# Recurrent layer: the second direction's product of gate and rate factors on GpSimd instead of VectorE

### What does this kernel compute?

```python
def coeffs(xb, d):                       # d = 0 forward, 1 backward
    r  = sigmoid(xb @ w_a[d] + b_a[d])   # blocks of 256 channels
    ig = sigmoid(xb @ w_x[d] + b_x[d])
    log_a = -8.0 * r * softplus(-lam[d])
    a = exp(log_a)
    u = sqrt(-expm1(2.0 * log_a)) * (ig * xb)
    return a, u
h[t] = a[t] * h[t-1] + u[t]              # for d = 1 from the last token to the first
y = ((h_forward + h_backward) * silu(g)) @ w_out
```

### Which lines change?

`gate_u` of direction 1 leaves VectorE's program and becomes `pool_u` in GpSimd's, as the last item of GpSimd's round. VectorE keeps the product of direction 0, now ahead of `gate_v` of direction 1. The operation, its operands and its semaphore count are the same; `pool_u` also waits for the product of direction 0, so that `r_u` counts in order.

```diff
+        def pool_u(e, c):
+            i = 2 * c + 1
+            e.wait_ge(r_w, i + 1)
+            e.wait_ge(r_v, i + 1)
+            e.wait_ge(r_u, i)
+            e.tensor_tensor(out=RG[i % 4], in0=RG[i % 4], in1=RT[i % 2], op=ALU.mult).then_inc(r_u, 1)
...
                 if c + 2 < NCT:
                     cast_x(e, c + 2)
+                if c < NCT:
+                    pool_u(e, c)
...
-        def gate_u(e, c, d):
-            i = 2 * c + d
+        def gate_u(e, c):
+            i = 2 * c
             e.wait_ge(r_w, i + 1)
             e.wait_ge(r_v, i + 1)
             e.tensor_tensor(out=RG[i % 4], in0=RG[i % 4], in1=RT[i % 2], op=ALU.mult).then_inc(r_u, 1)
...
                     gate_w(e, c, 1)
-                    for d in range(2):
-                        gate_v(e, c, d)
-                        gate_u(e, c, d)
+                    gate_v(e, c, 0)
+                    gate_u(e, c)
+                    gate_v(e, c, 1)
```

### Where does the old version spend its time?

One profiled execution on the slowest core, in us unless ns is written; L12 is line 12 of the kernel. 1 busy time (PEld: TensorE's weight loads), 2 busy tenths in 40 slices (PEclk: granted clock), 3 DMA queues, 4 the chain that ended last, 5 costly groups with the idle time before them and its releaser, 6 DMA issues.

```text
span 1837.0 us, 35370 instructions; the slowest of 8 cores (1827.2 to 1837.0 us)
## 1 busy us (share of the span) xinstructions
PE 1586.0 (86%) x10464; PEld 852.7 (46%) x10464; DVE 1520.2 (83%) x1956; ACT 1276.3 (69%) x1795; POOL 561.4 (31%) x744
## 2 busy tenths in 40 slices
PE   1799999999999999999988998887777777757987
PEld 0366556666566665566655444333233232322433
DVE  2776887988789888888877765499999999997986
ACT  2766667766678667777765333699999999998522
POOL 1034443445334444443442000032342342332000
PEclk9699999999999999999997998999999999988989
DMA  9522154431346323443238553224334334336256
GB/s 207 128 33 45 32 78 66 74 55 32 62 66 92 41 41 56 60 66 55 37 119 192 161 201 123 29 42 67 47 57 63 48 59 61 48 57 196 65 152 198
DMA packets 161778, 152.15 MB, mean 83 GB/s; under 512 B 100772, under 2 KB 133668, under 8 KB 159798
## 3 DMA queue, kind: packets, MB, share of 16 engines
q0 software_dynamic: 77216, 62.79, 24.6%
q1 hardware_dynamic: 81304, 78.69, 15.0%
q10 hardware_dynamic: 3072, 8.39, 1.5%
HBM read 164.20 MB, written 40.30 MB: 111 GB/s over the span
## 4 chain that ended last, share of the span: by engine, by line
PE 47%; DVE 17%; issue 16%; ACT 14%; POOLq 2%; POOL 2%; DMA 1%; DVEq 1%; ACTq 0%; SPq 0%
PE ps L809 21%; PE ps L732 6%; PE ps L684 5%; DVE arena L1859 4%; PE ps L832 3%; DVE arena L1853 3%; DVE arena L1825 3%; PE ps L1079 2%; ACT arena L1380 2%; ACT arena L1274 2%; ACT arena L1385 2%; POOLq L477 2%; ACT arena L1414 2%; DVE arena L1602 1%; PE ps L847 1%
## 5 line engine op out<-in xcount | busy, mean ns | idle before, releaser
L809 PE MATMUL ps<-arena 128*128 128x512 bf16 (+1 forms) x2560 | 537.0, 360 | 13.9 <-ACT arena L1228 5.4
L809 PEld LDWEIGHTS ps<-arena 128*128 128x128 bf16 x2560 | 241.0, 98 | 245.7 <-issue 32.3
L510 POOL TENSOR_SCALAR arena<-arena,small 128x512 f32<-128x512 f32 (+1 forms) x160 | 201.6, 1263 | 317.4 <-ACT arena L1236 316.5
L1079 PE MATMUL ps<-arena 128*128 128x512 bf16 (+1 forms) x640 | 179.5, 402 | 78.6 <-ACT arena L1380 63.2
L1380 ACT ACTIVATE arena<-ps,rgvh 128x512 f32<-128x512 f32 (+1 forms) x320 | 181.1, 655 | 25.1 <-DVE arena L1825 16.1
L1602 DVE SCALAR_TENSOR_TENSOR arena<-arena,small,ps 128x128 f32<-128x128 f32 x512 | 148.1, 339 | 20.7 <-ACT arena L1274 5.1
L585 POOL TENSOR_TENSOR arena<-arena 128x2048 f32<-128x2048 f32 x14 | 65.9, 4705 | 323.9 <-DVE arena L1835 323.9
L1021 PE MATMUL ps<-arena 128*128 128x512 bf16 (+1 forms) x640 | 132.7, 368 | 28.5 <-DVE arena L1786 25.5
L530 POOL TENSOR_SCALAR arena<-arena,small 128x128 bf16<-128x128 f32 x352 | 126.0, 375 | 99.2 <-DVE arena L1602 51.8
L1236 ACT ACTIVATE arena<-ps 128x512 f32<-128x512 f32 (+1 forms) x160 | 85.5, 554 | 100.4 <-PE ps L809 100.2
L1079 PEld LDWEIGHTS ps<-arena 128*128 128x128 bf16 x640 | 54.1, 104 | 202.9 <-issue 195.1
(11 more groups left out here) (175 smaller groups left out, 3237.8 us busy)
## 6 DMA issues: line engine op xcount, KB each, us to landing
arena<-hgw POOLq DMA_DIRECT2D x32, 512.0 KB, 9.9
arena<-adaw POOLq DMA_DIRECT2D x12, 1024.0 KB, 10.9
arena<-x SPq DMA_DIRECT2D x4, 2048.0 KB, 31.9
arena<-rgw POOLq DMA_DIRECT2D x32, 256.0 KB, 9.4
arena<-x SPq DMA_DIRECT2D x16, 512.0 KB, 6.0
x<-arena SPq DMA_DIRECT2D x16, 512.0 KB, 3.1
arena<-x SPq DMA_DIRECT2D x64, 128.0 KB, 3.7
out<-arena ACTq DMA_DIRECT2D x64, 128.0 KB, 2.4
```

Source lines behind the costliest of these rows:

```text
L510: e.tensor_scalar(out=sv, in0=sv, scalar1=c1v[:, h:h + 1], scalar2=c0v[:, h:h + 1], op0=ALU.mult, op1=ALU.add).then_inc(g_FR, 1)
L809: mm = e.matmul(pj_bank(h, t)[:, 0:sz], lhsT=wq[:, kc, i * 128:(i + 1) * 128], rhs=hT0[:, kc, s0:s0 + sz], start=(kc == 0), stop=(kc == 7))
L1079: mm = e.matmul(PU[u % 3][:, 0:sz], lhsT=axb[hh % 2][:, (axi * 2 + d) * 2 + ic, ao * 128:(ao + 1) * 128], rhs=xcb[hh % 2][:, ic, s0:s0 + s ...
```

### How fast was the old version?

| | |
|---|---|
| time, median of 3 | 1833.91 us (1833.02 to 1837.85) |
| profiled execution: span of the slowest core | 1837.0 us (cores 1827.2 to 1837.0) |
| busy over the span | PE 86%, VectorE (DVE) 83%, ScalarE (ACT) 69%, GpSimd (POOL) 31% |
| chain that ended last, by engine | PE 47%, DVE 17%, issue 16%, ACT 14% |
| recurrent layer's 16 rounds | about 1197 to 1735 us; starts of `gate_u` (L1865) 34.2 us apart |
| loads of `wx` and `wg` (arena<-rgw, 256 KB each) | 32, median 9.4 us from issue to landing |

### What was expected?

The prediction took VectorE to bound the recurrent layer. Exclusion at +2.75 us a round in some 15 of 16 rounds added 41 us and the late weight loads a little, for 1876 us, range 1850 to 1895.

### Did it help?

Slower: a run takes 3.2% more time than it did.

| | before | changed |
|---|---|---|
| time, median | 1833.5 us (1832.9 to 1837.9, 4 runs) | 1895.6 us (1884.1 to 1933.7, 4 runs) |
| ratio to the kernel before | | 1.0315 (95% interval 1.0247 to 1.0384) |
| span of the profiled execution | 1837.0 us | 1884.2 us |

What follows compares the result with a forecast made beforehand.

Steps and rivals of the forecast that it cites:

- the late load: GpSimd's weight loads, issued behind the product, slip some 20 us, leaving TensorE late by about 10 us; it adds a little.
- What bounds: In the recurrent layer VectorE, busy 99.06 of 100 us, bounds the time; GpSimd's delivery of the product counts.
- Exclusion: GpSimd's product and VectorE's forward scan, with two SBUF operands, would not run side by side: +2.75 us a round.
- Whichever goes first: In either order of forward scan and GpSimd product, 10.25 us stand where 7.5 us stood.
- mostly inside ScalarE's new slack: TensorE's lateness of about 10 us from the slipped weight loads would mostly be hidden by ScalarE's slack.
- 15 of 16 rounds pay, +41 us: Some 15 of 16 rounds pay the 2.75 us, as VectorE idles for ScalarE near the end: +41 us.
- The rival: Forward scan does not exclude GpSimd: VectorE about 32.1 us a round, ScalarE nearly 33, 1814 us; chance of faster 0.14.

### Why was the prediction right about the direction and the mechanism, and short by the late load?

- **What bounds.** It said that VectorE sets the rounds, the 34.2 us from one forward scan to the next, and that the delivery of GpSimd's product decides. That held: the backward scan waited 5.0 us for the product in each round.
- **Exclusion, the main cause.** It said that the forward scan and the product would not run side by side, since both take two operands from SBUF: +2.75 us a round. The round went from 34.2 to 36.7 us, +2.5 us, because VectorE gave up 2.56 us of work and got a wait of 5.03 us. That the exclusion is the cause is shown. With the additive input of 13 scans in PSUM (other data, the same sizes) the product took 5.05 us instead of 9.5, the rounds 33.3 us and the kernel 1840 instead of 1896 us; in the same execution the products beside the three scans left on SBUF still took 9.5 us; the same edit without a product on GpSimd changed nothing (1835.8 us). The Trainium skill, "SBUF — State Buffer", section "Who interferes with whom", has it that a VectorE instruction with two SBUF inputs contends with a GpSimd one that reads SBUF. By that rule the scan counts as such an instruction, and these traces agree, 9.51 us against 5.05.
- **"Whichever goes first."** It said the order would not matter. With the scan made to wait for the product, so that the two ran one behind the other, the rounds were 37.1 us, and the kernel took 1886 us in its one run: the order costs 0.4 us a round. A scan that starts under a running product was not measured.
- **The step that failed: the late load "adds a little".** Of the 1876 us about 1 us was for it (1834 + 41 = 1875). It saw that the weight loads behind the product would slip and leave TensorE late by about 10 us, "mostly inside ScalarE's new slack". That was true of the usual rounds: TensorE's waits of up to 8.4 us cost nothing there, as the rounds kept their 36.7 us when the loads were put ahead of the product. They stayed under the 10 us because the loads now landed in a median of 5.9 us instead of 9.4. It was not asked what each round has to hide them. In the round before the last TensorE makes the silu branch of the last two tiles ahead of the next gates, the second of them with the weights of that load, and VectorE has no convolution left, so nothing hides it: TensorE stood 19.3 us and the round took 58.2 us instead of 40.2, +18 us. With the loads put ahead of the product that round took 38.7 us and the kernel 1867 us; with the loads made late in the kernel before, and nothing else changed, it took 51.5 us, +11.3, and the kernel about 14 us more (7 to 21). So the term was mis-sized: 18 to 20 us in this kernel where about 1 was allowed.
- **"15 of 16 rounds pay, +41 us".** By the timelines 13 rounds paid, 32.4 us, and the last round and the end another 4.1; the start gave 2.7 back. That makes 34 us, 7 less than predicted.
- **The sum.** 1876 us was predicted, in a range of 1850 to 1895. The median was 1895.6 us, just past its upper end; the ratio puts the time at 1891 (1879 to 1904), and the two shortest of the four runs took 1884.1 and 1886.0 us, which is what 1833.5 + 34 + 18 gives. That the forecast came so near is in part luck: 7 us too much for the exclusion and 17 too little for the load partly cancel. With the loads ahead of the product the time was 1867 us, 8 us below the sum without the load's term.
- **The rival.** It said that without exclusion the kernel would take 1814 us, bounded by ScalarE at nearly 33 us a round. The run with one scan operand in PSUM and the loads ahead took 1822.7 us at 33.3 us a round, its last three rounds still excluded: the floor was rightly placed, its condition was not met. VectorE's own work, put at 32.1 us a round, comes to 34.2 - 2.56 = 31.6; ScalarE's was the larger either way.

Main cause of the measured 3.15%: GpSimd's product and VectorE's forward scan, both on SBUF operands, exclude one another, so each round is 2.5 us longer; second, the weight load queued behind the product adds about 18 us in one round. Putting the loads ahead alone took the kernel from 1.0315 to 1.0162 times the time before, the PSUM operand alone to 1.0015, both to 0.9926. By the medians the late load would be 28 us, but the changed kernel's is lifted by two longer runs (1905.2 and 1933.7 us); against its other two it is 17 to 19 us, and by the one long round 19.5 (58.2 against 38.7).

### What carries over to other kernels?

Before work moves from VectorE to GpSimd, look at what VectorE runs beside it: an operation with two SBUF operands, a scan too, takes turns with it, and moved work then costs its GpSimd time in full, about double its VectorE time here (5.05 against 2.56 us). Work next to VectorE operations that read one operand from PSUM ran undisturbed: the product in 5.05 us beside such a scan. And an engine that also issues loads should issue the next round's loads ahead of any work that waits for others; check the first and last rounds by themselves, since slack that hides a late load in thirteen rounds can be missing in the fourteenth.

### What did the runs show of the hardware that was not expected?

- A scan of 2304 float32 columns took 4.95 us with its additive input in SBUF or in PSUM alike, and the place of that one input decided whether GpSimd's product beside it took 9.51 or 5.05 us.
- The operation that had started first was not slowed at all: the scans kept 4.948 to 4.952 us in all 16 rounds of the changed kernel while the product bore the whole overlap. The kernel before has both orders in one round, the late one: a GpSimd sum that started 0.23 us after `gate_w` took 6.68 us instead of 4.55 while `gate_w` kept its 2.54, and then a `gate_w` that started under a GpSimd multiplication took 5.17 us while that kept its 4.09:

```profile
1670.52 2.54 DVE L1853 SCALAR_TENSOR_TENSOR arena<-arena 128x2304 f32<-128x2304 f32 x1
1670.75 6.68 POOL L585 TENSOR_TENSOR arena<-arena 128x2048 f32<-128x2048 f32 x1 [23.90 <-DVE arena L1835]
```

- The kernel before paid for the same exclusion in its usual rounds too: the two `gate_w` took 6.05 us there, as the first started under a GpSimd multiplication (from 1504.49, 4.11 us), and 5.02 us at 1715.66, where GpSimd did nothing.
- Issuing a weight load on GpSimd beside the backward scan, whose two inputs are in SBUF, was not held up: 0.96 us at 1695.37. Nor was it beside `gate_w` before, which has two SBUF inputs as well: 0.90 us. The exclusion showed for GpSimd's arithmetic only.
